# Encoder layer on eight cores: order of the first weight loads, layout of the sample rows, and place of the second tile's key, value, dt and first query products

## What was changed

Three things are changed.

1. The dt weights (`wdt`, 16 KB) are issued ahead of the first piece on GpSimd's casting queue, where they stood behind the seventh.
2. The sample rows `hbS` were [128, 8, 128] with 64 of each 128 columns used. They are now 512 adjacent columns, seen as [128, 8, 64]. The zeros that fill the other 64 columns are written to `xT_s` and not to `hbS`.
3. For tile 2 the stages kvh, k, v, dt and q 0 leave the list of projections behind the first mixer. They are put into the mixer's last full step: kvh and k ahead of its mt, v and dt ahead of its ya, q 0 ahead of its st. Behind the mixer q 1 now comes ahead of the statistics (sm, sv), and the two z products come after two and after four of the eight n1 steps, where they came after four and after eight. The dense products of tile 2 that moved, and q 1, use two banks in turn and not four.

```diff
-        hbS = sb("hbS", [128, 8, 128])
+        hbS_all = sb("hbS", [128, 1024])
+        hbS = hbS_all[:, 0:512].rearrange("p (c l) -> p c l", c=8)
...
             if t == 2:
-                return [("kvh", t, 0)] + tail_of + [("k", t, 0), ("v", t, 0), ("dt", t, 0), ("q", t, 0),
-                                                    ("sm", u, 0), ("sv", u, 0), ("q", t, 1)] + \
-                    n1[:4] + [("z", t, 0)] + n1[4:] + [("z", t, 1)]
+                return tail_of + [("q", t, 1), ("sm", u, 0), ("sv", u, 0)] + n1[:2] + [("z", t, 0)] + n1[2:4] + \
+                    [("z", t, 1)] + n1[4:]
...
                     between = [[], [("hal", 2, 0)]]
                     between += [[("xc", 2, c)] for c in range(8)]
+                    between += [[], [("kvh", 2, 0), ("k", 2, 0)], [("v", 2, 0), ("dt", 2, 0)], [("q", 2, 0)]]
...
-            e.dma_start(out=hbS[:, :, 0:64], in_=xs_d[:, :, :]).then_inc(d_xs, 16)
+            e.dma_start(out=hbS, in_=xs_d[:, :, :]).then_inc(d_xs, 16)
...
                 if st == "w0":
+                    e.dma_start(out=wdt[:].rearrange("p k c -> p (k c)"), in_=w_dt_d[:, :]).then_inc(d_wdt, 16)
                     load_cast(0)
                     e.wait_ge(d_x[2], 16)
                     for n in range(1, RING):
                         load_cast(n)
-                    e.dma_start(out=wdt[:].rearrange("p k c -> p (k c)"), in_=w_dt_d[:, :]).then_inc(d_wdt, 16)
...
             def dense(key, n=1, of=4):
+                of = 2 if key in (("k", 2), ("v", 2), ("dt", 2), ("q", 2, 0), ("q", 2, 1)) else of
                 rot["dense"] += 1
                 return bank(claim([rot["dense"] % (8 if key[1] < 2 else of)], key, n))
...
-            e.memset(hbS[:, :, 64:128], 0.0)
+            e.memset(xT_s[:, :, 64:128], 0.0)
...
-            e.tensor_copy(out=xT_s[:], in_=hbS[:]).then_inc(dve_xs, 1)
+            e.tensor_copy(out=xT_s[:, :, 0:64], in_=hbS).then_inc(dve_xs, 1)
...
-                                           in1=pair(BK[("oa", t, i)]).rearrange("p (c l) -> p c l", c=8), op0=ALU.mult,
+                                           in1=pair(BK[("oa", t, i)]).rearrange("p (c l) -> p c l", c=8)[:, :, 0:128 if t else 64], op0=ALU.mult,
```

More of the change, by code:

```diff
@@ L204, in rows @@
         def rows(t, b):
-            return hb[t % 2][:, :, cols(b)] if t else hbS[:]
+            return hb[t % 2][:, :, cols(b)] if t else hbS
         def x_of(t, kc, b):
@@ L704, in pool_program @@
                     e.wait_ge(dve_n1, N1[(0, 1)])
-                    e.dma_start(out=ys_d[:, :, :], in_=hbS[:, :, 0:64]).then_inc(d_ys, 16)
+                    e.dma_start(out=ys_d[:, :, :], in_=hbS).then_inc(d_ys, 16)
         def pe_program():
@@ L1158, in act_program @@
                     e.activation(out=sq[:, 0:w].rearrange("p (c l) -> p c l", c=8),
-                                 in_=rows(t, i) if t else hbS[:, :, 0:64], func=AF.Square).then_inc(act_sq1, 1)
+                                 in_=rows(t, i) if t else hbS, func=AF.Square).then_inc(act_sq1, 1)
                 elif st == "sm":
@@ L1179, in act_program @@
                     else:
-                        e.copy(out=hTs[:], in_=hbS[:, :, 0:64]).then_inc(act_hts, 1)
+                        e.copy(out=hTs[:], in_=hbS).then_inc(act_hts, 1)
                 elif st == "dn" and i % 4 == 3:
@@ L1459, in dve_program @@
                         e.wait_ge(pe_sm, no("sm", t - 1, 0))
-                    src = rows(t, i) if t else hbS[:, :, 0:64]
+                    src = rows(t, i) if t else hbS
                     with nc.allow_low_precision(reason="the sum is rounded once, to the format of the matmul that reads it"):
@@ L1482, in dve_program @@
                 elif st == "n1":
-                    h, k, n = hbS[:, :, 0:64], BK[("sm", 0, i)], N1[(0, i)] - 4
+                    h, k, n = hbS, BK[("sm", 0, i)], N1[(0, i)] - 4
                     gcol, bcol = (G2C, B2C) if i else (G1C, B1C)
@@ L1515, in dve_program @@
                 elif st == "dns":
-                    h = hbS[:, i, 0:64]
+                    h = hbS[:, i, :]
                     e.wait_ge(pe_dns, i + 1)
```

## The computation

```python
def trunk_layer(x, ...):
    proj = jnp.einsum('bld,de->ble', x, w_in)
    z, xbc, dt_raw, q, k, v = jnp.split(proj, ...)
    xbc = jax.nn.silu(conv4(xbc))                  # causal, depthwise, width 4
    dt = jax.nn.softplus(dt_raw + dt_bias)
    y, new_ssm = ssd_scan(xs, dt, a, bm, cm, ssm_state)
    y = gated_rms_norm(y + d_skip * xs, z, ssm_norm_w)
    o = band_attention(q, k, v, slopes, attn_sinks) # window of three 64-frame chunks
    mix = jnp.einsum('ble,ed->bld', jnp.concatenate([y, o], -1), w_out)
    h = layer_norm(alpha * x + mix, ln1_g, ln1_b)
    return layer_norm(alpha * h + swiglu(h, w_gate, w_up, w_down), ln2_g, ln2_b)
```

## Baseline

| | |
|---|---|
| timed runs, us | 1655.98, 1879.69, 1922.26 |
| profiled execution, us | 1661.37 |
| its span on the slowest core, us | 1660.3 |
| spans of the eight cores, us | 1651.5 to 1660.3 |
| granted TensorE clock, mean, of the eight cores | 0.968 to 0.971 |
| PE busy | 1514.7 us, 91% |
| DVE / ACT / POOL busy | 56% / 42% / 32% |
| 20 to 40 us: PE busy, clock, DMA share | 20.00 us, 1.00, 1.02 |
| 40 to 60 us: PE busy, clock, DMA share | 9.76 us, 0.69, 1.02 |
| 150 to 175 us: PE busy, clock, DMA share | 16.96 us, 0.80, 0.58 |
| 175 to 200 us: PE busy, clock, DMA share | 20.90 us, 0.95, 0.48 |
| 400 to 1400 us: PE busy, clock, DMA share | 983.32 us, 1.00, 0.48 |

### Its profile

One profiled execution on the slowest core, in us unless ns is written; L12 is line 12 of the kernel. 1 busy time (PEld: TensorE's weight loads), 2 busy tenths in 40 slices (PEclk: granted clock), 3 DMA queues, 4 the chain that ended last, 5 costly groups with the idle time before them and its releaser, 6 DMA issues.

```text
span 1660.3 us, 31758 instructions; the slowest of 8 cores (1651.5 to 1660.3 us)
## 1 busy us (share of the span) xinstructions
PE 1514.7 (91%) x10847; PEld 832.3 (50%) x10847; DVE 935.7 (56%) x1325; ACT 692.2 (42%) x1182; POOL 527.8 (32%) x526
## 2 busy tenths in 40 slices
PE   5667899999999999999999999999999999977991
PEld 2445554555445654466446554565446544553440
DVE  4657443666737664575738673675747662763112
ACT  3434432434525453444535452445435452543212
POOL 1432100251504351152504360253305350354034
PEclk9889899999999999999999999999999999997996
DMA  9998579834752366324652376225642356223531
GB/s 187 245 162 127 115 178 207 194 110 148 226 191 78 103 190 228 105 88 132 214 200 67 114 202 229 90 90 159 199 178 88 119 184 221 78 71 102 178 101 51
DMA packets 69339, 246.92 MB, mean 149 GB/s; under 512 B 9136, under 2 KB 9424, under 8 KB 68720
## 3 DMA queue, kind: packets, MB, share of 16 engines
q1 hardware_dynamic: 55040, 196.60, 36.6%
q0 software_dynamic: 13856, 47.76, 15.5%
q10 hardware_dynamic: 288, 0.52, 0.1%
HBM read 242.29 MB, written 39.87 MB: 170 GB/s over the span
## 4 chain that ended last, share of the span: by engine, by line
PE 80%; DVE 8%; issue 4%; DMA 4%; ACT 2%; POOL 1%; DVEq 0%; SPq 0%; ACTq 0%; POOLq 0%
PE bank L961 36%; PE bank L989 17%; PE bank L928 7%; PE bank L784 6%; DMA sb_wdt<-w_dt 2%; PE bank L774 2%; DVE sb_hb L1480 2%; DVE sb_hb L1476 1%; PE bank L855 1%; PE bank L844 1%; PE bank L840 1%; DMA sb_slot<-wp 1%; PE bank L876 1%; DMA sb_hb<-x 1%; PE bank L792 1%
## 5 line engine op out<-in xcount | busy, mean ns | idle before, releaser
L961 PE MATMUL bank<-sb_hT,sb_slot 128*128 128x512 bf16 x2816 | 619.6, 382 | 23.3 <-ACT sb_hT L1177 13.1
L961 PEld LDWEIGHTS bank<-sb_hT,sb_slot 128*128 128x128 bf16 x2816 | 276.0, 98 | 360.6 <-issue 37.0
L989 PE MATMUL bank<-sb_act,sb_slot 128*128 128x512 bf16 x1408 | 325.4, 379 | 2.5 <-DVE sb_act L1502 2.4
L1502 DVE TENSOR_TENSOR sb_act<-sb_sgf,bank 128x512 bf16<-128x512 f32 x176 | 119.1, 685 | 334.5 <-PE bank L961 334.1
L1219 ACT ACTIVATE sb_sgf<-bank 128x512 f32<-128x512 f32 x176 | 104.8, 596 | 343.9 <-PE bank L961 343.8
L989 PEld LDWEIGHTS bank<-sb_act,sb_slot 128*128 128x128 bf16 x1408 | 134.5, 98 | 153.1 <-issue 8.4
L1324 DVE SCALAR_TENSOR_TENSOR sb_F<-sb_pre,sb_cf,sb_F 128x512 f32<-128x512 bf16 x192 | 195.6, 1024 | 19.0 <-ACT sb_F L1068 5.3
L784 PE MATMUL bank<-sb_xT,sb_slot 128*128 128x512 bf16 x704 | 158.2, 382 | 5.3 <-ACT sb_xT L1010 4.3
L659 POOL TENSOR_SCALAR sb_rms<-sb_rss 128x2 f32<-128x2 f32 x33 | 6.3, 191 | 478.3 <-ACT sb_gn L1135 478.3
L928 PEld LDWEIGHTS bank<-sb_mix,sb_wout 128*128 128x128 bf16 x2112 | 123.4, 100 | 13.0 <-issue 8.3
L928 PE MATMUL bank<-sb_mix,sb_wout 128*128 128x128 bf16 x2112 | 126.8, 222 | 3.4 <-DVE sb_sgf L1404 1.7
(11 more groups left out here) (243 smaller groups left out, 1901.9 us busy)
## 6 DMA issues: line engine op xcount, KB each, us to landing
sb_slot<-wscr SPq DMA_DIRECT2D x307, 512.0 KB, 4.1
sb_hb<-x SPq DMA_DIRECT2D x32, 512.0 KB, 7.6
y<-sb_hb POOLq DMA_DIRECT2D x32, 512.0 KB, 4.2
sb_slot<-wp POOLq DMA_DIRECT2D x29, 512.0 KB, 11.6
wscr<-sb_slot SPq DMA_DIRECT2D x29, 512.0 KB, 9.9
sb_xT<-x POOLq DMA_DIRECT2D x28, 256.0 KB, 7.4
wscr<-wp POOLq DMA_DIRECT2D x13, 512.0 KB, 17.1
sb_hb<-w_out SPq DMA_DIRECT2D x1, 2048.0 KB, 26.2
```

The costliest lines, as they stand in the source:

```text
L961: m = e.matmul(pt, sl[:, kc, cols(jj)], hT[:, kc, :], start=kc == 0, stop=kc == 7)
L989: m = e.matmul(pt, slot_f[slot_of(t, w)][:, k, :], act_b[:, f, :], start=f == 0, stop=f == 21)
L1502: e.tensor_tensor(out=act_b[:, j, :], in0=sg[jj], in1=bank(BK[("gu", t, j, 1)]), op=ALU.mult).then_inc(EV[("gu", t, j, 1)][0], 1)
```

## Forecast, written ahead of the run

The prediction took TensorE, busy 91% of the span, as the bound. 5 us gained at the start and 2 us lost at the mixer's end made 3 us less than 1655.98 to 1661.37 us: 1655 us, range 1646 to 1667.

## Measured

Change in run time: +0.3%.

The changed kernel is slower by 0.3%: the ratio of its time to that of the kernel before is 1.003, with a 95% interval of 1.0019 to 1.0041. Its five executions have a median of 1662.7 us; the five of before measured beside them one of 1658.5 us, and the 32 of before measured beside the experiments one of 1657.6 us. Executions in which the cores of one die ran at a lower clock (1696 us and more, the 1879.69 and 1922.26 us of the table of before among them) are left out everywhere.

What follows compares the result with a forecast made beforehand.

Steps and rivals of the forecast that it cites:

- The last output product starts 4 us later: First mixer's last step: k's copy ahead of the mix, v, dt and q ahead of ya and st; 4 us after 168.61.
- The chain behind it shortens by 2 us: From the last output product's end over row sums and n1 steps: products ahead of the sums hid 2 us at most.
- The term for the mixer's end as a whole: First mixer's last step and the chain behind it: 4 us later, 2 us shorter, a net loss of 2 us.
- 5 us are gained at the start: Start: TensorE's 10.1 us wait for the dt weights goes, about 5 us come back as a new wait, 5 are gained.
- The new wait that I foresaw: Tile 1's query pieces, landing at 62.9 and about 67.5 us, asked for at about 58 us: about 5 us of wait.
- The sample rows' layout counts 0: Load of the sample rows at the start: the layout shortens a load nobody waits for, 0 us.
- The other side of the prediction: Query pieces no earlier, first mixer held back as before, last step's chain 8 us longer: 1666 us; no chance of its own.

## Review

### Why the prediction was wrong

The prediction was 1655 us, 3 us faster, from 5 us gained at the start and 2 us lost at the mixer's end. Measured are 1662.7 us, 4 to 5 us slower than the kernel before (ratio 1.003). The time lies in the range of 1646 to 1667 us, but on the other side of no change.

**The main cause** is the second tile's products in the first mixer's last step. Moved alone, with nothing else changed, they make the kernel slower by 0.26% (interval 0.13 to 0.39%) and the mean span of the cores longer by 3.8 us. They hold the chain from ya (the scan's output product) over st (the product that updates the state) and mt (the transposes ahead of the output product) to the last output product on two paths. On TensorE, v and dt stand in front of ya and q in front of st. On the other engines, ScalarE's copy of k stands in front of its copy of the mix, which the output product reads, and waits 2.6 us for VectorE's kvh (two copies inside the key and value tiles), which stands behind a 1.95 us row reduction. With the products behind the chain's stages and kvh ahead of the reduction the mean span was 1653.2 us, with none of these products moved 1653.0 us, and with the whole change 1656.9 us. With only one of the two put right it was 1656.6 us (the products) and 1655.8 us (kvh). That both are needed is shown by these four; how much each path costs by itself is not, and whether the two banks that the moved products share add to it was not tried.

**"The last output product starts 4 us later": the step that failed most.** It started 7.2 us later with the moved products alone. The path was seen (k's copy ahead of the mix, products ahead of ya and st), but mis-sized: the output product of the last block but one came 4.7 us later, and from there to the last one, with q in front of st, it took 2.5 us more (13.3 against 10.8 us). The 4 us were an estimate that left 3.6 of the 7.6 us of moved products to the waits of the last step; the waits took up 0.4 us in all. Of the two waits ahead of mt on core 3, the first went from 1.90 to 0.25 us, but the second only from 3.53 to 3.00 us: its end hangs on ScalarE's gating of the rows, which stands behind the copy of the state that st makes, so work put in front of st moves it instead of filling it.

**"The chain behind it shortens by 2 us"** was too small: it gave back 3.4 us (from the last output product's start to the first feed-forward group it is 35.6 us with the moved products alone and 39.0 us before). The 2 us were about right for what they stood for: 1.9 us came back ahead of the statistics, which now stand behind one q product and no longer behind 7.6 us of products. The other 1.5 us came between the statistics and the first feed-forward group, where a q product and two z products had changed places, and the sum had nothing for them. The term for the mixer's end as a whole was a loss of 2 us and measured 3.8 us.

**"5 us are gained at the start"** did not reach the end. The wait did go, which was 10.1 us in the first profile of before and 6.6 to 9.8 us on the cores in the second. The new wait that I foresaw, for the query pieces, did not come: they did not stay at 62.9 and 67.4 us, but the first was there at 58.0 us and its product began at 61.9 us. In its place stood a wait of 4 to 5 us for VectorE ahead of the transposes of the sample's state, and ScalarE's copy of the last query product was waited for 4 to 5 us and not 3. In that second profile, an ordinary execution, the first score product starts at 76.3 us; with the dt weights alone it starts at 73.6 us, so the term was 2.7 us and not 5. Of these, 2.0 us were lost again in the mixer in waits of TensorE at issue (for nothing that the profile shows; 2.44 us in the mean against 0.49 us). In the mean span of the cores 0.8 us were left, in the time of the slowest core nothing that can be measured: the dt weights alone gave a ratio of 1.0003 (0.9989 to 1.0017). That a gain at the start is carried to the end unchanged was the other step that failed.

**"The sample rows' layout counts 0"** holds: with it and the dt weights first the mean span was 0.4 us above that of the dt weights alone, with standard errors of 0.2 us each.

**The other side of the prediction** had the query pieces as late as before, the last step's chain grow by 8 us, and the time at 1666 us. The growth was close to what happened (7.2 us). No gain at the start reached the time either, but not by late query pieces, which came in time.

### What to carry to other kernels

Work put into a gap of an engine fills it only where the chain does not pass that work: ask what ends the gap, and put the work behind the last product that this end needs, not ahead of it. Here q in front of st took 0.5 us out of a wait of 3.5 us. A stage that is moved goes with all its shares on all engines: the k product fitted into a gap of TensorE, but its copy on ScalarE stood ahead of the copy that the chain waits for, and waited itself for VectorE; follow every engine's share before moving one. A wait that is taken out near the start is worth what reaches the end on the slowest core, so read a later milestone over all cores, and from more than one profile, before counting it.

### What the runs showed that was not expected

A wait of TensorE at issue is one for nothing that the profile shows. In the first mixer these waits (those over 0.25 us) stand at two fixed places of the program, whatever moved around them: the second of two decay products in all ten profiles, and the second score product of a pair in eight. Two more places came in with the moved products: inside the output product of the last block but one (0.4 and 1.5 us on two cores of the whole change, 3.2 us in the mean of the cores when kvh is put ahead of the row reduction), and, where v, dt and q also stand later, ahead of the v product (1.1 us on two cores). The waits grew where TensorE came there earlier: 0.49 us in the mean before, 0.43 us with the moved products alone, 2.44 us with the dt weights alone, 1.43 us with the dt weights and rows, 2.87 us with the whole change. With the dt weights alone and with the whole change the second score product came 4.07 and 3.57 us late. In the second of these cases a DMA queue for instructions, q8, had one packet from 136 to 140 us, which took 1.9 us (3.0% of 16 engines over 4 us), and the product started at 139.50 us:

```profile
q8 instruction: 1, 0.02, 3.0%
...
139.50 0.38 PE L842 MATMUL bank<-sb_uq,sb_kT 128*128 128x512 bf16 x1 [3.57 <-issue]
```

The packet ended at 138.05 us, 1.45 us before the product. It is so everywhere: in the ten profiles, on all cores, each of the 106 waits over 0.25 us ended 0.92 to 1.57 us after the end of a 16 KB packet of this queue, while most of these packets come 6 to 20 us apart. So the waits end with the arrival of instructions, and q8 is read from this as TensorE's queue. Why the packets came late is open: no run took the load off the DMA engines, and with the dt weights alone the longest wait (4.07 us) stood on the core whose DMA share between 130 and 140 us was the lowest, 0.77, where the eight had 0.77 to 1.05.

The Trainium skill, in "Runtime: NRT & Kernel Launch", section "Instruction fetch mechanics", says that each engine's instructions are streamed in blocks of 16 KiB by a DMA queue of the sequencer's own, and that crossing a block's border is mostly hidden. The packets of 16 KB agree with the blocks. That the crossing is mostly hidden holds for the first mixer of the kernel before (0.49 us in the mean of the cores) and not for that of the changed kernel, with 2.87 us in the mean and up to 3.57 us at one place.

The second thing is the scatter between profiles of the same kernel: TensorE's wait for the dt weights was 9.1 to 10.8 us on the eight cores in one and 6.6 to 9.8 us in the other, and the mean of the spans differed by 2.0 us, over half the effect studied here (3.5 us in the mean span).
